# Output projection as one fp32 matmul on undivided operands, with a new layout and load order of the expert ring

**Profiler page.** The page is one execution under the profiler, slowest core; times in us unless marked ns, Lnnn a source line. Parts: engine busy times, 40 slices in busy tenths (PEclk is TensorE's granted clock), DMA queues, the critical chain, the costliest instruction groups (busy, mean ns, idle before and its releaser), DMA issues. The chain is left out here.

```text
span 1360.3 us, 15340 instructions
## 1 busy us (share of the span) xinstructions
PE 1174.6 (86%) x5344; PEld 661.7 (49%) x5344; DVE 575.7 (42%) x1275; ACT 464.5 (34%) x1107; POOL 335.3 (25%) x342
## 2 busy tenths in 40 slices
PE   6889999989995999888489899999899779997781
PEld 5754554557782444332167445455577624432230
DVE  5436763348553222112354467533593612221113
ACT  5123553352231333223342235534531323332220
POOL 5522000017411333221144220000372023332210
PEclk9989999999996999989889899999999879999996
DMA  7331310230449999999733013102306599999995
GB/s 263 88 83 31 124 62 1 63 123 21 185 169 359 410 409 411 411 411 413 275 136 113 11 31 124 63 7 56 124 21 274 192 359 410 410 411 411 411 386 199
DMA packets 89468, 287.83 MB, mean 212 GB/s; under 512 B 16397, under 2 KB 21604, under 8 KB 80160
## 3 DMA queue, kind: packets, MB, share of 16 engines
q1 hardware_dynamic: 75706, 263.16, 50.6%
q0 software_dynamic: 10240, 16.82, 3.3%
q10 hardware_dynamic: 3430, 6.71, 1.4%
HBM read 278.76 MB, written 24.64 MB: 223 GB/s over the span
## 5 line engine op out<-in xcount | busy, mean ns | idle before, releaser
L1250 PE MATMUL bank<-expert_gate_up,xeT 128*64 128x512 f32 x1024 | 242.5, 615 | 44.9 <-DMA expert_gate_up<-w_exp_up_dram 41.9
L973 PE MATMUL bank<-hT,ring 128*128 128x512 f32 x512 | 253.4, 603 | 2.5 <-ACT gate_tanh L608 1.6
L1726 DVE TENSOR_TENSOR gu<-bank,gu_half 64x512 f32<-64x512 f32 x64 | 43.7, 683 | 346.8 <-ACT gu_half L784 346.8
L1250 PEld LDWEIGHTS bank<-expert_gate_up,xeT 128*64 128x64 f32 x1024 | 81.3, 141 | 196.6 <-issue 131.1
L1828 POOL DMA_INDIRECT y_rows<-y_expert,idx_scatter x64 | 64.8, 1013 | 325.2 <-ACT y_expert L804 269.6
L1272 PE MATMUL bank<-expert_down,heT 128*64 128x512 f32 x512 | 124.0, 601 | 9.1 <-issue 2.1
L784 ACT ACTIVATE gu_half<-bank 64x512 f32<-64x512 f32 x64 | 38.0, 593 | 241.7 <-PE bank L1250 241.7
L1803 POOL TENSOR_TENSOR w_oab_lo<-ring,w_oab_hi 128x512 fp32r<-128x512 f32 x32 | 46.0, 1460 | 301.7 <-ACT w_oab_hi L701 301.7
L973 PEld LDWEIGHTS bank<-hT,ring 128*128 128x128 f32 x512 | 83.9, 191 | 64.2 <-issue 58.7
L1523 DVE TENSOR_REDUCE unit_stats<-bank 128x1 f32<-128x128 f32 (+3 forms) x64 | 31.4, 491 | 125.2 <-PE bank L1032 125.2
L1823 POOL DMA_INDIRECT gathered<-h_rows,idx_gather x64 | 65.9, 1029 | 63.2 <-issue 30.5
(11 more groups left out here) (195 smaller groups left out, 1979.7 us busy)
## 6 DMA issues: line engine op xcount, KB each, us to landing
expert_gate_up<-w_exp_gate_dram SPq DMA_DIRECT2D x64, 1024.0 KB, 18.3
expert_gate_up<-w_exp_up_dram SPq DMA_DIRECT2D x64, 1024.0 KB, 22.2
expert_down<-w_exp_down_dram SPq DMA_DIRECT2D x64, 1024.0 KB, 21.8
ring<-w_in_dram SPq DMA_DIRECT2D x10, 2048.0 KB, 10.3
ring<-w_o_dram SPq DMA_DIRECT2D x4, 2048.0 KB, 11.0
y_loaded<-y_rows SPq DMA_DIRECT2D x8, 1024.0 KB, 7.9
ring<-w_in_dram SPq DMA_DIRECT2D x4, 1024.0 KB, 9.8
ring<-w_ob_dram SPq DMA_DIRECT2D x2, 2048.0 KB, 7.6
```

The source lines that it names most:

```text
L973: ins = pe.matmul(b[:, :], w[:, k, col:col + P], hT[:, k, :], start=k == 0, stop=k == KD - 1)
L1250: ins = pe.matmul(bank[2 + e % 2][n * SLOTS:(n + 1) * SLOTS, :], xeT[:, e % 2, c, n * SLOTS:(n + 1) * SLOTS], w[:, n * 4 + c], start=c == ...
```

**Timings so far.**

- median of 3 runs: 1360.53 us (1359.5 to 1362.44)
- profiled execution: 1362.11 us, span 1360.3 us, mean granted clock 0.954
- TensorE matmul busy: 1174.6 us (86%)
- VectorE, ScalarE, GpSimd busy: 575.7, 464.5, 335.3 us
- HBM read and written: 278.76 and 24.64 MB

**Reference program.**

```python
def mixer_block(x, ...):
    h = rmsnorm(x, attn_norm)
    proj = h @ w_in
    ...
    ya = sliding_window_attention(qa, ka, va, a_sinks, rel_table) @ w_oa
    ...
    yb = causal_block_attention(qb, kb, vb) @ w_ob
    gates = jax.nn.sigmoid((glog + b_gate).astype(jnp.float32)).astype(x.dtype)
    ga, gb = gates[..., :D_MODEL], gates[..., D_MODEL:]
    return (ga * ya + gb * yb) @ w_o

def hier_moe(h, ...):    # 4 groups of 8 experts; top group, then its top 2 experts
    ...
    def expert_block(args):
        xb, e = args
        return (jax.nn.silu(xb @ w_gate[e]) * (xb @ w_up[e])) @ w_down[e]
    ...

def reference(...):
    for l in range(DEPTH):
        x = x + mixer_block(x, ...)
        x = x + hier_moe(rmsnorm(x, ffn_norm[l]), ...)
    return x
```

**Patch.** The product with `w_o` is one fp32 matmul per block, on the merged activations and on the weights as they were loaded; the halves and the work of three engines that made them are gone, and the factor 0.5 of the merge moves into VectorE's addition to `x`. `gate_t` gets another order of its axes. The freed SBUF carries another layout of the expert ring. Gate and up of expert 2 and down of experts 0 and 1 are loaded once the gate projections are done; gate and up of 0, 1 and 3 and down of 2 after `y`; the rest during and after `mixed`. The gather buffers move into the space of `hT`, so that clearing them waits for the router's logits. The next layer's first weight chunk is loaded two experts later.

```diff
-        gath = at("gathered", [P, BUFS, T], F32, 170 * K)
-        xeT = at("xeT", [P, 2, 4, P], F32, 178 * K)
-        gtmp = at("gu_half", [P, 2, T], F32, 182 * K)
+        gath = at("gathered", [P, BUFS, T], F32, 112 * K)
+        xeT = at("xeT", [P, 2, 4, P], F32, 120 * K)
+        gtmp = at("gu_half", [P, 2, T], F32, 124 * K)
...
-        GU_AT, DN_AT = (0, 48, 32, 16, 80, 112), (204, 212, 64, 158, 188, 136)
+        GU_AT, DN_AT = (0, 48, 32, 170, 80, 16), (204, 212, 188, 160, 64, 136)
...
+                    sp.wait_ge(gates_ps, JOBS)
+                    load_gate_up(2)
+                    load_down(0)
+                    load_down(1)
+                    sp.wait_ge(mg, 1)
...
+                    def first_loads():
+                        sp.wait_ge(y_ps, KD)
+                        load_gate_up(0)
+                        load_gate_up(1)
+                        load_down(2)
+                        load_gate_up(3)
+                        sp.wait_ge(mg, KD)
+                        load_down(3)
+                        sp.wait_ge(wo_ps, TT)
+                        load_down(4)
+                        sp.wait_ge(wo_ps, 2 * TT)
+                        load_gate_up(4)
+                        load_gate_up(5)
+                        sp.wait_ge(h2_dma, 16 * TT)
+                        load_down(5)
...
-                        for e in range(WSLOTS):
-                            if rnd is FIRST:
-                                if e == 0:
-                                    sp.wait_ge(y_ps, KD)
-                                if e == 2:
-                                    sp.wait_ge(wo_ps, 4)
-                                if e == 3:
-                                    sp.wait_ge(wo_ps, 8)
-                                if e == 5:
-                                    sp.wait_ge(lg_ps, TT)
...
-                        sp.wait_ge(gu, EXP - 4 + CREDIT)
+                        sp.wait_ge(gu, EXP - 2 + CREDIT)
                         load_c0(l + 1)
...
-                    act.wait_ge(w_in_dma["wo0"], 16)
-                    for m in range(KD):
-                        if m >= 2:
-                            wab_split(m)
-                        act.activation(wo_hi[0][:, m, :], wo_tile(0, m), ACT.Copy).then_inc(wo_h[0], 1)
-                    act.wait_ge(w_in_dma["wo1"], 16)
-                    act.wait_ge(y_ps, KD - 1)
-                    for k in range(KD):
-                        act.activation(wo_hi[1][:, k, :], wo_tile(1, k), ACT.Copy).then_inc(wo_h[1], 1)
-
+                    for m in range(2, KD):
+                        wab_split(m)
...
+                    act.wait_ge(lg_ps, TT)
                     act.activation(gath[:, :, :].rearrange("p a b -> p (a b)"), X[:, 0:2, :].rearrange("p a b -> p (a b)"),
                                    ACT.Copy, scale=0.0).then_inc(gath_ok, 1)
...
-                            ins = three_passes(bank[i][:, :], mT[k // 4][:, k % 4, 0, ts], mT[k // 4][:, k % 4, 1, ts],
-                                               wo_hi[nh][:, k, :], wo_lo[nh][:, k, :], k == 0, k == KD - 1)
+                            if tt == 0 and k == 0:
+                                pe.wait_ge(w_in_dma[f"wo{nh}"], 16)
+                            ins = pe.matmul(bank[i][:, :], gate_t[k // 4][:, 0, k % 4, ts], wo_tile(nh, k),
+                                            start=k == 0, stop=k == KD - 1)
...
-                        hi, lo = mT[m // 4][:, m % 4, 0, :], mT[m // 4][:, m % 4, 1, :]
-                        ch.step(dve.tensor_tensor(s[:, 1], s[:, 0], s[:, 1], ALU.add))
-                        ch.step(dve.tensor_scalar(hi, s[:, 1], 0.5, None, ALU.mult))
-                        dve.scalar_tensor_tensor(lo, s[:, 1], 0.5, hi.bitcast(F32), ALU.mult,
-                                                 ALU.subtract).then_inc(mg, 1)
+                        dve.tensor_tensor(s[:, 0], s[:, 0], s[:, 1], ALU.add).then_inc(mg, 1)
...
-                        dve.tensor_tensor(xv, bank[i][:, :], xv, ALU.add).then_inc(xw, 1)
+                        dve.scalar_tensor_tensor(xv, bank[i][:, :], 0.5, xv, ALU.mult, ALU.add).then_inc(xw, 1)
```

More of the change, by code:

```diff
@@ L168, in trunk @@
         vA = at("vA", [P, TT, P], F32, 168 * K)
-        gate_t = [at("gate_tanh0", [P, 4, 2, T], F32, 16 * K), at("gate_tanh1", [P, 4, 2, T], F32, 152 * K)]
+        gate_t = [at("gate_tanh0", [P, 2, 4, T], F32, 16 * K), at("gate_tanh1", [P, 2, 4, T], F32, 152 * K)]
         fsq = at("ffn_squares", [P, 512], F32, 150 * K)
@@ L183, in trunk @@
         wab_lo = [at(f"w_oab_lo{z}", [P, 4, D], F32R, 16 * s_ * K) for z, s_ in enumerate(WAB)]
-        mT = [at("mergedT0", [P, 4, 2, T], F32R, 16 * K), at("mergedT1", [P, 4, 2, T], F32R, 152 * K)]
         WO = [4, 5]
-        wo_hi = [at("w_o_hi0", [P, KD, 512], F32R, 32 * K), at("w_o_hi1", [P, KD, 512], F32R, 170 * K)]
-        wo_lo = [at(f"w_o_lo{n_}", [P, KD, 512], F32R, 16 * s_ * K) for n_, s_ in enumerate(WO)]
         xn = at("xn", [P, TT, D], F32, 170 * K)
@@ L309, in trunk @@
         oab_h, oab_l, wab_h, wab_l = (sem(n) for n in ("oabT_hi_ok", "oabT_lo_ok", "w_oab_hi_ok", "w_oab_lo_ok"))
-        wo_h, wo_l = ([sem(f"w_o_{n}{i}_ok") for i in range(2)] for n in ("hi", "lo"))
         wo_ps, xw = sem("wo_ps"), sem("x_mixed")
@@ L361, in gate_job @@
             b_ = bank[7] if q < MLA_JOBS else bank[6 + q % 2]
-            return (2, 0, 3, 2)[c_], j_ * P, gate_t[c_ // 2][:, j_, z_, :], 4 * (c_ // 2) + j_, z_, b_
+            return (2, 0, 3, 2)[c_], j_ * P, gate_t[c_ // 2][:, z_, j_, :], 4 * (c_ // 2) + j_, z_, b_
         def col_rows(l):
@@ L448, in _ @@
                     load("wo1", (k_view(5, 512), wo_v[:, :, 512:1024]))
[L450 to L453, removed]
                     def load_gate_up(e):
@@ L464, in load_down @@
                                      w_down[l, e].rearrange("(p k) n -> p (k n)", k=2)).then_inc(wdn_ld[s], 16)
-                    def turns(rnd):
-                        for e in range(WSLOTS):
-                            if rnd is FIRST:
-                                if e == 0:
-                                    sp.wait_ge(y_ps, KD)
-                                if e == 2:
-                                    sp.wait_ge(wo_ps, 4)
-                                if e == 3:
-                                    sp.wait_ge(wo_ps, 8)
-                                if e == 5:
-                                    sp.wait_ge(lg_ps, TT)
-                            else:
+                    sp.wait_ge(gates_ps, JOBS)
@@ new lines, in _ @@
+                    load_gate_up(2)
+                    load_down(0)
+                    load_down(1)
+                    sp.wait_ge(mg, 1)
+                    sp.dma_start(wr[:, :, 0:GROUPS], w_rg[l].rearrange("(k p) n -> p k n", p=P)).then_inc(late_ld, 16)
+                    sp.dma_start(wr[:, :, GROUPS:], w_re[l].rearrange("(k p) n -> p k n", p=P)).then_inc(late_ld, 16)
+                    sp.dma_start(gffn[:, :], ffn_norm[l].unsqueeze(0).broadcast_to([P, D])).then_inc(late_ld, 16)
+                    def first_loads():
[13 more added lines that the diff above has]
+                        load_down(5)
@@ L478, in turns @@
+                    def turns(rnd):
+                        if rnd is FIRST:
+                            first_loads()
+                        else:
+                            for e in range(WSLOTS):
                                 sp.wait_ge(yp, rnd * EXP + CREDIT)
[L479 to L482, removed]
+                                load_gate_up(e)
+                                load_down(e)
@@ L1142, in mixed @@
                                 pe.wait_ge(mg, k + 1)
-                            if tt == 0:
-                                pe.wait_ge(wo_h[nh], k + 1)
-                                pe.wait_ge(wo_l[nh], k + 1)
-                            ins = three_passes(bank[i][:, :], mT[k // 4][:, k % 4, 0, ts], mT[k // 4][:, k % 4, 1, ts],
-                                               wo_hi[nh][:, k, :], wo_lo[nh][:, k, :], k == 0, k == KD - 1)
+                            if tt == 0 and k == 0:
+                                pe.wait_ge(w_in_dma[f"wo{nh}"], 16)
+                            ins = pe.matmul(bank[i][:, :], gate_t[k // 4][:, 0, k % 4, ts], wo_tile(nh, k),
+                                            start=k == 0, stop=k == KD - 1)
                             if k == KD - 1:
@@ L1565, in _ @@
                     for m in range(KD):
-                        s = gate_t[m // 4][:, m % 4, :, :]
+                        s = gate_t[m // 4][:, :, m % 4, :]
                         b0 = 4 + 2 * (m % 2)
@@ L1805, in _ @@
                         ins.then_inc(wab_l, 1)
[L1806 to L1812, removed]
                     pool.wait_ge(wo_ps, 1)
-                    pool.wait_ge(wo_l[1], KD)
                     pool.memset(hrow[SLOTS:P, :, :], 0.0).then_inc(gath_ok, 1)
```

**Predicted.** It took TensorE to bound the mixer and DMA the expert stage's end, so an earlier expert 0 is kept. 16 - 1 + 4 + 1.5 + 3.5 = 24 us per layer, 48 for two: 1312.5, taken as 1314 us, range 1304 to 1327.

**Effect.** The edit hardly moved the run time (+0.35%).

The changed kernel takes 1365.84 us (median of 12 executions, 1363.96 to 1368.55), the kernel before 1361.91 us on the same chips: ratio 1.0035, 95% interval 1.0028 to 1.0042. It became 0.35% slower, where 1314 us was forecast. The profiled execution's span grew from 1360.3 to 1363.6 us.

A forecast was written before the change was run, and what follows sets the result against it.

The forecast's parts named there:

- the price of an fp32 matmul: Output projection: an fp32 block takes 0.43 us instead of 0.68 for three fp32r passes, saving 16 us per layer.
- The strongest way to slower: Output projection: TensorE granted half its clock, fp32 blocks take 0.86 us, time about 1373 us; chance of slower 0.015.
- The merge: Merge before the output projection: two VectorE steps fewer per block end TensorE's wait, saving 4 us over eight blocks.
- the hand-over: From merge to output projection: the shorter merge saves about 1.5 us more per layer.
- The gather: First gather takes about 2.5 us instead of 6.11, with most experts loaded before, saving 3.5 us per layer.
- The ring: Expert loads: same bytes into as many slots, only earlier; with all six full, the new order gives little itself.
- VectorE's routing as a new limit: Last two tiles of the output projection: VectorE's routing becomes the limit and takes back about 1 us per layer.
- The later load of the next layer's first weight chunk: End of the expert loads: the next layer's first projection chunk still queues behind the last expert and costs nothing.

**Why the prediction was wrong.**

**The step that failed: the price of an fp32 matmul.** It was forecast that the output projection falls from 0.68 us per block, three fp32r passes, to 0.43 us, and 16 us per layer were the largest term of the sum. A block takes 0.86 us. The 0.43 came from the gate projections of the kernel before, where six records take 2.58 us; but one fp32 matmul of 128x512 leaves two records, so that six records are three matmuls. The page before said so by its counts: the gate projections are 16 jobs of 8 blocks in 2 layers, 256 matmuls, and their line has x512; so it is in the changed projection, with 128 matmuls and x256. The term is 64 x (0.859 - 0.683) = +11.3 us per layer instead of -16. The Trainium skill, FP8 and Floating Point Precision, section TensorE Precision Notes, says that true fp32 takes four passes through the array. By that rule, the trace agrees: 0.859 us is 3.8 times the 0.227 us of one fp32r pass, so full fp32 is the dearer way as soon as the split takes only three.

**This is the main cause of the outcome, and it is shown.** The kernel became slower because each fp32 block costs TensorE 0.18 us more than the three fp32r passes that it replaces. With the projection put back to three fp32r passes in the changed kernel, all on undivided operands, the kernel took 1346.78 us against 1359.45 us for the kernel before on the same chip (ratio 0.9906, interval 0.9889 to 0.9923), and the projection took 52.4 us in each layer instead of 63.4. What is left of the change then is a gain of 0.9%, and the fp32 matmul costs 1.3%. That kernel leaves out the low halves, so it prices the passes and is not one to keep: ScalarE rounds the weights again, but VectorE's and GpSimd's work on the low halves stays away.

**The strongest way to slower was named with the right number and the wrong cause.** The forecast held that blocks of 0.86 us, through a halved clock, would give 1373 us. The blocks did take 0.86 us, with the granted clock at 1.00 throughout the projection of both layers. The 1373 us left out the 3.5 us per layer of the gather; with them that sum gives 1366 us, the measured time: the price of the block was right there, and its cause, the clock, was not.

**The merge: right in what it ends, half right in its reason, and less in layer 1 than forecast.** It was forecast that two VectorE steps fewer per block end a wait of TensorE, for 4 us over the eight output blocks and 1.5 at the hand-over. In layer 0 the output blocks took 44.5 us instead of 48.1, at a mean granted clock of 0.96 both times. In layer 1 they took 44.6 instead of 46.6, only 2.0 us less, but there the clock was 1.00 before and 0.96 after; the forecast had no such step. What made the clock fall after and not before stays open. Layer 1 reached the end of these blocks 3.6 us sooner in all; the other 1.6 us lie between the first expert loop and the blocks, a stretch that varied from 299.9 to 303.3 us over the seven kernels, and are not explained. The wait for merged blocks inside the projection, 3.2 us in both layers together, went to zero, as forecast.

The number of steps alone was not the reason. With both steps put back in the changed kernel the output blocks got 0.6 us longer in each layer and the time stayed (1366.02 us, ratio 1.0044, interval 1.0027 to 1.0061), as the last step took 0.69 us. With subtractions on GpSimd beside them, like those that the change removed, it took 1.41 us, TensorE waited again (47.6 us for the output blocks of layer 1 against 45.2 without GpSimd's part, both at a clock of 0.96), and the kernel took 1371.64 us (ratio 1.0081, interval 1.0064 to 1.0098). Long steps alone did not bring the wait back, and long steps with GpSimd's load did; the change removed both. GpSimd's load without the long steps was not run. The Trainium skill, SBUF — State Buffer, section SBUF: two separate sides, states that a VectorE instruction with two SBUF inputs and a GpSimd one that reads SBUF exclude each other on a shared pair of ports. The trace agrees for this step, which took 0.69 us alone and 1.41 us beside a GpSimd subtraction.

**The gather: right.** Forecast was a first gather of 2.5 us instead of 6.1, worth 3.5 us per layer. It took 3.00 us, and the stretch from the projection's end to the first reload shrank by 3.6 and 3.5 us. With 4 MB of the early loads held back until the projection was done, in the same layout, the DMA share beside the gather was 1.02 instead of 0.28 (425 to 430 us, layer 0), the gather took 6.13 us again and the kernel 1370.34 us (ratio 1.0076, interval 1.0059 to 1.0092).

**The ring: right.** It was said that the order by itself gives little beside the gather, as all six slots are full before the first reload either way. The DMA share falls to 0.13 before that reload, and the loop again runs at 411 GB/s. With the fp32 projection in the kernel before and the ring left alone, the kernel took 1372.97 us (ratio 1.0087, interval 1.0055 to 1.0119), so the new ring is worth about 7 us, by the ends of the intervals 2 to 12 us: the gather's 3.5 us in each of the two layers, and nothing beside it that shows.

**VectorE's routing as a new limit, 1 us per layer:** this did not come up, as the projection's blocks got slower and not faster.

**The later load of the next layer's first weight chunk, forecast to cost nothing:** no run put it back alone. The stretch in which it falls, layer 0 from the first reload on, is 2.1 us longer than before, but with the fp32 projection in the kernel before, where this load stands as it did, it is 1.2 us longer as well; so it stays open.

With the fp32 term at +11.3 us, the routing's 1 us left out and the other terms as forecast, the sum is 11.3 - 4 - 1.5 - 3.5 = +2.3 us per layer, 4.6 us for both, against 3.3 us between the profiled spans and 3.9 us between the medians. That it comes so near is in part luck: the output blocks of layer 1 gave 2.0 us and not 4, 1.6 us came ahead of them, and the stretch from the first reload to the end of its layer is 2.1 us longer in layer 0 and 2.2 us shorter in layer 1. No run was made for these shifts of the expert loops, and the two cancel.

**What to carry to other kernels.**

Before a duration from the profile is used as a price, its count has to be divided by the number of calls in the code: an fp32 matmul shows as two records, and its price is the distance between calls. For a product that three fp32r passes do well enough, full fp32 on this shape is a quarter dearer on TensorE (0.859 us against 0.683). By this case's numbers it can pay only where the splitting work costs more time than that; here TensorE was the limit of the projection and it did not. Loads that are put ahead of a small transfer which everything waits for are worth what they take out of its way, even where the bandwidth in all stays the same.

**What the runs showed of the hardware that was not expected.**

- A 128x512 fp32 matmul costs 0.859 us at full clock and appears as two records of about 0.59 us each; three fp32r passes cost 0.683 us.
- The projection took 63.44 or 63.45 us in both layers of all five kernels with the fp32 matmul, whatever the loads and the other engines did; TensorE was busy throughout (63.50 of 63.50 us in layer 0 of the changed kernel).
- An fp32 `scalar_tensor_tensor` of 128x512 with both inputs in SBUF took 0.69 us on VectorE, and 1.41 us where GpSimd subtracted tiles of the same size beside it.
- The first indirect gather landed in 3.0 us where the weight loads ran out beside it (DMA share 0.28 from 425 to 430 us) and in 6.1 us where 4 MB more were still to be loaded (share 1.02 in the same window).
- The same eight output blocks took 48.1 us in layer 0 and 46.6 us in layer 1 of the kernel before, at mean granted clocks of 0.96 and 1.00. A fall of the clock to its lower level (1.2 of 2.4 GHz) for part of a stage can come and go with a change elsewhere, so stages are compared with their clocks beside them.
